# Padding the bias-source products to 128 rows and 128 columns of the TensorE array

## The diff under test

The three table tiles become 128 rows by 160 columns and the `hot` buffers get 128 rows. Group A's six heads stay in columns 0 to 5, group B's move to columns 32 to 37, everything else is zero. The two products of each source now take a stationary operand of 128 rows by 128 columns (columns 0 to 127 for A, 32 to 159 for B) and 128 moving rows, and write 128 rows of PSUM, of which the same six are taken. The number of products, their moving columns, their place in the program and what they wait for stay. POOL sets the table and the buffers to zero first; the table's DMA becomes two (A's and B's columns) and moves behind the first four weight units, with a wait for POOL's settings.

```
--- before.py
+++ after.py
@@ -98,6 +98,8 @@
 
 SOURCES = source_chunks()
 HOT_BUFS = 3
+B_COL = 32
+TABLE = B_COL + P
 
 
 def front():
@@ -271,9 +273,9 @@
     dec_sink = sb(ctx, "dec_sink", [QROWS, 1])
     taps = sb(ctx, "taps", [P, 2, 3])
     past = sb(ctx, "past", [P, 2, 2])
-    table = sb(ctx, "table", [BUCKETS + LOG_PARTS, AH + BH])
-    table_hi = sb(ctx, "table_hi", [BUCKETS + LOG_PARTS, AH + BH], F32R)
-    table_lo = sb(ctx, "table_lo", [BUCKETS + LOG_PARTS, AH + BH], F32R)
+    table = sb(ctx, "table", [P, TABLE])
+    table_hi = sb(ctx, "table_hi", [P, TABLE], F32R)
+    table_lo = sb(ctx, "table_lo", [P, TABLE], F32R)
     q = sb(ctx, "q", [P, AH, TOK])
     conv = sb(ctx, "conv", [P, 2, TOK])
     new_kv = sb(ctx, "new_kv", [DEC_T, 512])
@@ -332,7 +334,7 @@
     raw_at = ExitStack()
     bias_raw = sb(raw_at, "bias_raw", [P, 2, NEAR + FAR_ALL])
     raw_at.close()
-    hot = sb(early, "hot", [BUCKETS + LOG_PARTS, HOT_BUFS, 512], F32R)
+    hot = sb(early, "hot", [P, HOT_BUFS, 512], F32R)
     source = sb(early, "source", [AH, 2, 512])
     near_rstd = sb(early, "near_rstd", [P, 2 * PART + 2 * BLOCKS])
     q_rstd = sb(early, "q_rstd", [P, PART])
@@ -596,9 +598,10 @@
             sp.dma_start(gains[:], d["gains"]).then_inc(gain_in, 16)
             for unit in STREAM[:FIRST_UNITS]:
                 load(unit)
-                if unit == ("xo", 0):
-                    sp.dma_start(table[0:BUCKETS, :], d["rel_bias"]).then_inc(table_in, 16)
                 if unit == STREAM[RAW - 1]:
+                    sp.wait_ge(constants_set, 4)
+                    sp.dma_start(table[0:BUCKETS, 0:AH], d["rel_bias"][:, 0:AH]).then_inc(table_in, 16)
+                    sp.dma_start(table[0:BUCKETS, B_COL:B_COL + BH], d["rel_bias"][:, AH:]).then_inc(table_in, 16)
                     for to, name in ((ident, "ident"), (sinks, "sinks"), (taps, "taps"), (past, "past")):
                         sp.dma_start(to[:], d[name]).then_inc(const_in, 16)
                     sp.dma_start(minus_sinks[:], d["sinks"]).then_inc(const_in, 16)
@@ -670,16 +673,20 @@
             nc.gpsimd.memset(mean_of[:], 1.0 / D).then_inc(constants_set, 1)
 
             pool.wait_ge(constants_set, 2)
-            nc.gpsimd.memset(table[BUCKETS:, :], 1.0).then_inc(constants_set, 1)
-
+            nc.gpsimd.memset(table[:], 0.0).then_inc(constants_set, 1)
             pool.wait_ge(constants_set, 3)
+            nc.gpsimd.memset(table[BUCKETS:BUCKETS + LOG_PARTS, :], 1.0).then_inc(constants_set, 1)
+            pool.wait_ge(constants_set, 4)
+            nc.gpsimd.memset(f32(hot[:]), 0.0).then_inc(constants_set, 1)
+
+            pool.wait_ge(constants_set, 5)
 
             def load_hot(i):
 
                 c0, n, _ = SOURCES[i]
                 if i >= HOT_BUFS:
                     pool.wait_ge(acc_done, ENTRY["source", i - HOT_BUFS] + 1)
-                pool.dma_start(hot[:, i % HOT_BUFS, 0:n], d["hot"][:, c0:c0 + n].bitcast(F32R)).then_inc(hot_in[i % HOT_BUFS], 16)
+                pool.dma_start(hot[0:BUCKETS + LOG_PARTS, i % HOT_BUFS, 0:n], d["hot"][:, c0:c0 + n].bitcast(F32R)).then_inc(hot_in[i % HOT_BUFS], 16)
 
             def store_source(i):
 
@@ -890,9 +897,9 @@
                     pe.wait_ge(table_split, 2)
                 pe.wait_ge(hot_in[i % HOT_BUFS], 16 * (i // HOT_BUFS + 1))
                 wait_bank(e)
-                heads = slice(0, AH) if of_a else slice(AH, AH + BH)
-                pe.matmul(acc[e % ACC][0:AH, 0:n], table_hi[:, heads], hot[:, i % HOT_BUFS, 0:n], start=True, stop=False)
-                pe.matmul(acc[e % ACC][0:AH, 0:n], table_lo[:, heads], hot[:, i % HOT_BUFS, 0:n], start=False, stop=True).then_inc(acc_done, 1)
+                heads = slice(0, P) if of_a else slice(B_COL, B_COL + P)
+                pe.matmul(acc[e % ACC][:, 0:n], table_hi[:, heads], hot[:, i % HOT_BUFS, 0:n], start=True, stop=False)
+                pe.matmul(acc[e % ACC][:, 0:n], table_lo[:, heads], hot[:, i % HOT_BUFS, 0:n], start=False, stop=True).then_inc(acc_done, 1)
 
             def values_weight(part, k, n):
                 return value_w[part][:, k // 2, (k % 2) * 512:(k % 2) * 512 + n]
@@ -1283,8 +1290,8 @@
             take_squares(("xo", 2))
             split_hi(("own", 2))
             split_hi(("own", 3))
-            act.wait_ge(table_in, 16)
-            act.wait_ge(constants_set, 3)
+            act.wait_ge(table_in, 32)
+            act.wait_ge(constants_set, 4)
             nc.scalar.copy(table_hi[:], table[:]).then_inc(table_split, 1)
             act.wait_ge(stat_done, 1)
             inverse_root([near_rstd[:, 0:PART]], [log_mean[:, 0:PART]], [stat[0][:, 0:PART]], (log_done, 1), rstd_done)
```

## What the kernel has to compute

```
bias = table[t5_bucket(delta * d)]        # table: 32 buckets x 12 heads (6 of A, 6 of B)
s    = einsum(q, k) * SCALE + bias         # then masked, softmax, times v
...
x = x + rmsnorm(mixer(rmsnorm(x)));  x = x + rmsnorm(relu(rmsnorm(x) @ w_up)**2 @ w_down)
```

## The kernel as it stood

| | |
|---|---|
| three timed runs | 503.48, 516.72, 516.89 us (median 516.72) |
| the profiled execution | 502.13 us; span of its slowest core 500.3 us, 1.83 us lie around it |
| spans of the 8 cores | 498.4 to 500.3 us |
| granted TensorE clock, mean by core | 0.991 to 0.996 of full |
| TensorE matmul | 487.5 us busy, 97% of the span, 3623 records |
| TensorE weight load | 454.4 us, 91% |
| VectorE, ScalarE, GpSimd | 283.3, 231.9, 112.3 us |
| DMA | 73.73 MB, mean 147 GB/s |

### Profiler output for the unedited kernel

How to read it: one execution, slowest core, us unless ns; L and a number is a source line. 1 busy time by engine, 2 the same in 40 slices (tenths; PEclk the granted TensorE clock), 3 DMA queues, 4 the chain that set the end, 5 groups by cost and what they waited for, 6 DMA issues and landing times.

```text
span 500.3 us, 9184 instructions; the slowest of 8 cores (498.4 to 500.3 us)
## 1 busy us (share of the span) xinstructions
PE 487.5 (97%) x3623; PEld 454.4 (91%) x3623; DVE 283.3 (57%) x552; ACT 231.9 (46%) x429; POOL 112.3 (22%) x180
## 2 busy tenths in 40 slices
PE   9999999999999999999999999999999999999992
PEld 9999999877899988675989999999999999999992
DVE  3778622982255467554676567556555544444434
ACT  5556302640134347432576546766566543343321
POOL 0011078212142045302310210433333300000000
PEclk9999999999999999999989999999999999999997
DMA  7788510630053516552233770877667766666712
GB/s 201 214 234 236 162 70 1 171 102 10 14 99 52 165 41 109 155 134 31 45 89 91 250 210 33 235 237 207 215 224 210 229 212 204 222 217 204 220 52 86
DMA packets 28428, 73.73 MB, mean 147 GB/s; under 512 B 11021, under 2 KB 13663, under 8 KB 27696
## 3 DMA queue, kind: packets, MB, share of 16 engines
q1 hardware_dynamic: 26640, 70.99, 49.2%
q0 software_dynamic: 1744, 2.15, 1.9%
HBM read 70.63 MB, written 8.68 MB: 159 GB/s over the span
## 4 chain that ended last, share of the span: by engine, by line
PE 94%; DVE 3%; ACT 2%; issue 1%; DVEq 0%; POOL 0%; ACTq 0%; POOLq 0%
PE bank L827 25%; PE bank L828 24%; PE bank L829 24%; PE bank L950 3%; PE squares L1090 2%; PE squares L1098 2%; PE bank L1027 2%; PE bank L1062 2%; PE squares L1082 1%; PE bank L1002 1%; PE bank L1038 1%; PE bank L1068 1%; PE bank L1145 1%; PE bank L894 1%; ACT prob L1364 1%
## 5 line engine op out<-in xcount | busy, mean ns | idle before, releaser
L1490 DVE TENSOR_TENSOR w_lo<-raw,w_hi 128x1024 fp32r<-128x1024 f32 x85 | 103.9, 1225 | 71.5 <-ACT w_hi L1245 71.5
L1245 ACT CAST w_hi<-raw 128x1024 fp32r<-128x1024 f32 x85 | 88.7, 1046 | 86.1 <-PE bank L829 81.0
L827 PE MATMUL bank<-m_hi,w_hi 128*128 128x264 f32 x320 | 91.8, 287 | 0.7 <-DVE m_lo L1798 0.6
L828 PE MATMUL bank<-m_lo,w_hi 128*128 128x264 f32 x320 | 90.7, 283 | 0.0
L829 PE MATMUL bank<-m_hi,w_lo 128*128 128x264 f32 x320 | 90.6, 283 | 0.0
L827 PE MATMUL bank<-a_hi,w_hi 128*128 128x264 f32 x256 | 72.6, 284 | 0.0
L828 PE MATMUL bank<-a_lo,w_hi 128*128 128x264 f32 x256 | 72.5, 283 | 0.0
L829 PE MATMUL bank<-a_hi,w_lo 128*128 128x264 f32 x256 | 72.5, 283 | 0.0
L827 PEld LDWEIGHTS bank<-m_hi,w_hi 128*128 128x128 f32 x320 | 60.2, 188 | 1.5 <-issue 0.7
L828 PEld LDWEIGHTS bank<-m_lo,w_hi 128*128 128x128 f32 x320 | 60.3, 188 | 0.0
L829 PEld LDWEIGHTS bank<-m_hi,w_lo 128*128 128x128 f32 x320 | 60.0, 188 | 0.0
(11 more groups left out here) (237 smaller groups left out, 998.9 us busy)
## 6 DMA issues: line engine op xcount, KB each, us to landing
raw<-in_w SPq DMA_DIRECT2D x92, 512.0 KB, 5.0
out_o_a_k_s<-in_cache_a_k SPq DMA_DIRECT2D x8, 382.5 KB, 5.9
out_o_a_v_s<-in_cache_a_v SPq DMA_DIRECT2D x8, 382.5 KB, 6.2
bias_raw<-bias_source SPq DMA_DIRECT2D x24, 96.0 KB, 4.7
raw<-in_dec_k SPq DMA_DIRECT2D x1, 1920.0 KB
dec_v<-in_dec_v SPq DMA_DIRECT2D x1, 1920.0 KB, 11.8
bias_raw<-bias_source SPq DMA_DIRECT2D x12, 104.0 KB, 6.8
x<-in_xq SPq DMA_DIRECT2D x1, 1056.0 KB, 6.9
```

The source lines that it names most:

```text
L827: pe.matmul(out, w[0], x[0], start=first, stop=False)
L828: pe.matmul(out, w[0], x[1], start=False, stop=False)
L1245: last = nc.scalar.copy(half(w_hi, unit), raw_of(unit))
L1490: last = nc.vector.tensor_tensor(half(w_lo, unit), raw_of(unit), f32(half(w_hi, unit)), ALU.subtract)
```

## Expected

TensorE, holding 94% of the chain of waits, was taken as the bound. Ten source products at 0.28 us plus the seventh at 0.19 made 3.0 us, so 502.13 - 3.0 = 499.1 us; range 497.5 to 514.5.

## On the chip

Change in run time: -0.58%.

The changed kernel is faster by a little: the ratio of its runs to those of the kernel before is 0.9942, 95% interval 0.9922 to 0.9962, so 2.9 us of 502.2. The median over all its 11 timed runs, 513.93 us (498.11 to 555.86), lies above the 502.20 of before only because more of its runs were disturbed ones, with a whole die at a lower clock; the ratio leaves those out. The profiled execution took 499.62 us with a span of 497.8 (core 7; the seven others 494.7 to 496.0); before it was 502.13 and 500.3.

What follows compares the result with a forecast made beforehand.

Steps and rivals of the forecast that it cites:

- The sum: Eleven source products on TensorE: ten win 0.28 us each, the seventh 0.19, together 3.0 us, giving 499.1 us.
- The range: Timed result 8 times in 10 within 497.5 to 514.5 us; the forecast's own range 498.2 to 500.6.
- The shape, not the waits: Around source products the shape change costs 0.28 us per passage; the rival blamed waits: no gain, 502.1 us, chance 0.08.
- The weight load at nothing: Source products' 22 loads grow from 0.080 to 0.19 us, 2.4 us in all, counted as hidden beside the matmul ahead.
- the second rival: Source products' wide weight loads lie bare, each adding 0.11 us to TensorE's line: 504.5 us, chance 0.05.
- The start at nothing: Moving the table's 0.43 us load on SP wins nothing: TensorE still begins at 14.75, when the bridge of constant products ends.
- The constants: On SP's queue, one load more moves their end from 7.75 to about 8.2; next weight load held until 9.07 anyway.
- The buffers' setting: GpSimd sets the hot buffers' 1536 columns to zero at the start: at most 2.4 us, done by 4.1.
- What is late next: First near-value product moves from 97.09 to 96.35; the value weights' last low half ends at 96.04, leaving 0.3 us margin.
- The third: TensorE waits at value weights, or a later bias tile or transfer stands still: gain partly given back, 500.5 us, chance 0.12.
- the fourth rival: Shapes still cost half the loss elsewhere, say at the two source halves writing 128 rows of a bank: 500.6 us, chance 0.04.

Runs made afterwards that it cites:

- the pairs: Kernel before, 35 by 6 unchanged, first eight source products two and two behind every second near product: ratio 1.0040; with four hot buffers instead of three, 0.9978.
- The stacked kernel: Changed kernel with high and low table one below the other in one operand, hot loaded twice, one product per source: ratio 0.9889 to the kernel before.
- the 3.5 us wait of core 0: Seen in the changed kernel with one product per source plus attention's 32-row far tiles padded to 128 rows, three hot buffers: ratio 0.9853 to the kernel before.

## Looking back

### Why the prediction was right, and where it wasn't

**The sum** (3.0 us, 499.1): 3.06 by distances, 499.62 for the profiled execution, 2.9 by the ratio. Ten passages gave 0.27 to 0.30 each and the seventh 0.17 (mean over the cores), together 3.0; the pairs gave 0.27 for each passage by another way. The range held the median of 513.93 only by its upper part, which stood there for the distance among the runs shown and for nothing in the profile; that the median lies inside says nothing for the mechanism. The distances do.

**The shape, not the waits:** right, by the pairs with four buffers. But the step that called the cause "35 by 6" within the full array missed half of it: the columns win nothing, rows alone decide, and not by less than 128 but by a step between 64 and 72. The Trainium skill's rule that a change of tiling mode drains the engine ("TensorEngine Tiling (Array Packing)", "Tiling Modes") agrees with the rows side of the trace, 0.28 per passage. The same section also lists 128 rows by 32 columns as a mode of its own. Whether 128 by 6 runs in it no run here shows, but it lost nothing on its way in and out (53.20 us).

**The weight load at nothing:** right at ten of the eleven sources, whose loads start with the matmul ahead. It was wrong at the seventh, behind four products of two columns. In the changed kernel its starts and, behind them, its loads are:

```profile
120.98 0.50 PE L921 MATMUL bank<-mean_of,sums 128*128 128x2 f32 x4
121.34 0.48 PE L901 MATMUL bank<-hot,table_hi 128*128 128x512 f32 x1
121.67 0.39 PE L902 MATMUL bank<-hot,table_lo 128*128 128x512 f32 x1
121.90 0.40 PE L834 MATMUL bank<-value_w_hi,near_hi 128*128 128x512 f32 x1
...
121.32 0.19 PEld L901 LDWEIGHTS bank<-hot,table_hi 128*128 128x128 f32 x1
121.43 0.19 PEld L902 LDWEIGHTS bank<-hot,table_lo 128*128 128x128 f32 x1
```

The first load starts only 0.02 us ahead of its own matmul, and the halves are 0.33 apart in place of 0.23; with 6 columns they are 0.23 to 0.24. So the seventh won 0.2 us on its way out and 0.07 on its way in, and lost 0.10 to its wide load. The price of the second rival was mis-sized as well: in the kernel with 35 rows and 128 columns, where loads do lie bare, it was 1.13 us and not 2.4, because only the second of each pair delays anything; the first lies in the gap that is there anyway.

**The start at nothing:** right. The bridge still ends last. The first line is from the chain of waits of the changed kernel (start, us, what), the others from its timeline:

```profile
1.03 14.37 PE bank L957 x100
...
1.61 1.38 POOL L680 MEMSET hot<- 128x1536 f32 x1
7.59 0.43 SPq L608 DMA_DIRECT2D low<-in_zeros  x1
10.37 3.89 SPq L573 DMA_DIRECT2D raw<-in_w  x2
13.72 1.22 DVE L1497 TENSOR_TENSOR w_lo<-raw,w_hi 128x1024 fp32r<-128x1024 f32 x1
15.16 0.37 PE L834 MATMUL bank<-near_hi,w_hi 128*128 128x264 f32 x1
```

The bridge ends at 1.03 + 14.37 = 15.40 by the model; the low half is done at 14.94, 0.2 ahead of the first product. On the core that I read before it was 1.1, but it differs from core to core in both kernels: on core 3 of the kernel before it is 0.14. This core's first product is 0.41 later than the 14.75 forecast. The eight cores start at 13.73 to 15.16, mean 14.43 (before 14.74); the pairs, whose start is that of the kernel before, have a mean of 14.43 too, so the difference can't be put down to the change. The constants end at 8.02 (8.2 forecast), ahead of the next weight load at 10.37. The buffers' setting took 1.38 of the 2.4 allowed.

**What is late next:** right, with the margin as forecast. The value weights' last low half ends at 94.21 + 2.35 = 96.56, the first near-value product starts at 96.87, 0.31 later:

```profile
94.21 2.35 DVE L1488 TENSOR_TENSOR value_w_lo<-raw,value_w_hi 128x1024 fp32r<-128x1024 f32 x2
96.87 0.39 PE L834 MATMUL bank<-value_w_hi,near_hi 128*128 128x512 f32 x1
```

The stacked kernel then used the margin up and waited 0.4 us there. The third and the fourth rival did not come about in the change. (By its own terms the third's price is 2 x 0.75 = 1.5, so 500.6 us and not 500.5.)

### What to carry to other kernels

Where a product of few contraction rows stands alone between full ones, read the distance between starts on its way in and out; if it is longer than the beat, pad its rows past half the array with zeros, and leave the columns alone: a wide load can lie bare where the products ahead of it are short. Padded rows cost TensorE nothing here, so they can also carry work: two accumulating products of 35 rows became one. Before such work is moved closer together, ask which buffer's reload it then catches up with.

### What I had not expected of the hardware

- The step between 64 and 72 rows, and that 128 by 6 costs nothing (53.20 us against 56.80 for 64 by 64).
- In a product of 35 rows a wide load is not hidden even behind its own twin: 0.33 from half to half with 128 columns, 0.23 with 6.
- After the 3.5 us wait of core 0, when TensorE had been busy for 1.54 of 5.00 us, the granted clock was 0.50 (1.2 GHz) in the next 5 us; together they made the source stretch 6.4 us longer, more than the change had won.
